# Value products of a head pair issued one step later, right behind the next pair's scores

### What does this kernel compute?

```
q, k, v, ... = split(rms_norm(x) @ w_in)
o_n = softmax(q_n k_n^T * scale + bias_n) v_n          # n = 0..3, 4 heads each, 256 tokens
y   = o_n @ w_branch[n]                                # 256 -> 1024
g_n = sigmoid(h @ w_gate + b_gate)
x   = x + (sum_n g_n * y_n) @ w_o
x   = x + square(relu(rms_norm(x) @ w_ff1)) @ w_ff2
```

### What does the change do?

`values` of a pair moves from the odd step behind `turn_prob` to the even step after it, between the `scores` of the pair after next and the `turn_prob` of the next pair. ScalarE's copy of the transposed probabilities stays at its step, which gets a name of its own (`TURNED`), and `heads_hi` and `heads_lo` move one step later with the products. The first three `("y", n)` chunks move one gate chunk later, from steps 15, 19 and 23 to 16, 20 and 24. No instruction is added or taken away.

```diff
-Y_AFTER = {3 * n + 6: n for n in range(NB - 1)}
+Y_AFTER = {3 * n + 7: n for n in range(NB - 1)}
...
-SCORES, SOFTMAX, TURN, VALUES, HEAD_OUT = 8, 9, 10, 11, 12
+SCORES, SOFTMAX, TURN, TURNED, VALUES, HEAD_OUT = 8, 9, 10, 11, 12, 13
...
                     for i in pair_heads(HEAD_OUT, s):
                         heads_hi(i, l)
-                    for i in pair_heads(VALUES, s):
+                    for i in pair_heads(TURNED, s):
                         probT_evac(i, l)
...
                     for j2 in pairs_at(SCORES, s):
                         scores(j2, l)
+                    for j2 in pairs_at(VALUES, s):
+                        values(j2, l)
                     for i in pair_heads(TURN, s):
                         turn_prob(i, l)
-                    for j2 in pairs_at(VALUES, s):
-                        values(j2, l)
```

### What does the profiler show before the change?

How to read it: one execution, slowest core, us unless ns; L and a number is a source line. 1 busy time by engine, 2 the same in 40 slices (tenths; PEclk the granted TensorE clock), 3 DMA queues, 4 the chain that set the end, 5 groups by cost and what they waited for, 6 DMA issues and landing times.

```text
span 830.8 us, 14799 instructions
## 1 busy us (share of the span) xinstructions
PE 816.9 (98%) x5763; PEld 749.1 (90%) x5763; DVE 544.4 (66%) x805; ACT 409.6 (49%) x698; POOL 45.7 (5%) x81
## 2 busy tenths in 40 slices
PE   7999999999999999999999999999999999999996
PEld 6999979999899999999899999799988999999995
DVE  6687676865776665555767675687665865555663
ACT  6356655655454444333464475575545544333442
POOL 1420000000010000000013100000000100000000
PEclk9999999999999999999999999999999999999999
DMA  8976534536347555566546755334353665566541
GB/s 248 227 233 198 158 120 135 150 105 204 101 156 237 169 174 178 200 202 199 170 128 194 241 167 177 116 102 153 126 177 104 212 199 178 197 202 198 170 137 50
DMA packets 100851, 141.09 MB, mean 170 GB/s; under 512 B 4797, under 2 KB 87041, under 8 KB 100801
## 3 DMA queue, kind: packets, MB, share of 16 engines
q1 hardware_dynamic: 99296, 137.12, 52.1%
q0 software_dynamic: 1216, 3.17, 1.7%
q10 hardware_dynamic: 288, 0.11, 0.1%
HBM read 139.33 MB, written 1.05 MB: 169 GB/s over the span
## 4 chain that ended last, share of the span: by engine, by line
PE 93%; DVE 3%; ACT 1%; issue 1%; POOL 1%; DMA 1%; POOLq 0%; ACTq 0%; DVEq 0%
PE bank_w L1190 20%; PE bank_w L1192 19%; PE bank_w L1191 19%; PE bank_acc L1190 8%; PE bank_acc L1191 8%; PE bank_acc L1192 8%; PE bank_acc L1286 2%; PE bank_o L1315 2%; PE bank_acc L1298 2%; DVE w_lo L810 2%; DMA cst<-in_table 1%; PE bank_x L1263 0%; PE bank_x L1268 0%; POOL rstd L498 0%; PE bank_x L1259 0%
## 5 line engine op out<-in xcount | busy, mean ns | idle before, releaser
L810 DVE TENSOR_TENSOR w_lo<-raw,w_hi 128x1024 fp32r<-128x1024 f32 (+1 forms) x256 | 309.0, 1255 | 49.6 <-ACT w_hi L575 49.5
L1190 PE MATMUL bank_w<-act_hi,w_hi 128*128 128x256 f32 x1008 | 287.9, 286 | 0.0
L1192 PE MATMUL bank_w<-act_hi,w_lo 128*128 128x256 f32 x1008 | 285.8, 283 | 0.0
L1191 PE MATMUL bank_w<-act_lo,w_hi 128*128 128x256 f32 x1008 | 285.2, 283 | 0.0
L575 ACT ACTIVATE w_hi<-raw 128x1024 fp32r<-128x1024 f32 (+1 forms) x256 | 257.0, 1060 | 26.7 <-DMA raw<-in_w_gate 12.9
L1190 PEld LDWEIGHTS bank_w<-act_hi,w_hi 128*128 128x128 f32 x1008 | 191.6, 190 | 6.9 <-ACT big L696 3.5
L1191 PEld LDWEIGHTS bank_w<-act_lo,w_hi 128*128 128x128 f32 x1008 | 190.9, 189 | 1.8 <-issue 0.5
L1192 PEld LDWEIGHTS bank_w<-act_hi,w_lo 128*128 128x128 f32 x1008 | 191.2, 190 | 0.0
L704 ACT ACTIVATE part_hi<-big 128x512 fp32r<-128x512 f32 x32 | 20.3, 633 | 194.2 <-DVE big L1038 191.5
L1190 PE MATMUL bank_acc<-w_hi,part_hi 128*128 128x512 f32 x256 | 100.3, 392 | 0.0
L1191 PE MATMUL bank_acc<-w_lo,part_hi 128*128 128x512 f32 x256 | 100.3, 392 | 0.0
(11 more groups left out here) (180 smaller groups left out, 938.5 us busy)
## 6 DMA issues: line engine op xcount, KB each, us to landing
raw<-in_w_ff SPq DMA_DIRECT2D x128, 512.0 KB, 4.7
raw<-in_w_gate SPq DMA_DIRECT2D x64, 512.0 KB, 4.7
raw<-in_w_in SPq DMA_DIRECT2D x32, 536.0 KB, 5.5
raw<-in_w_o SPq DMA_DIRECT2D x16, 512.0 KB, 4.5
raw<-in_w_branch SPq DMA_DIRECT2D x16, 256.0 KB, 4.5
raw<-in_w_branch SPq DMA_DIRECT2D x8, 512.0 KB, 4.6
xs<-in_x SPq DMA_DIRECT2D x2, 512.0 KB, 4.6
out_y<-big SPq DMA_DIRECT2D x4, 256.0 KB, 2.1
```

Of the source, the lines that this page charges most:

```text
L810: nc.vector.tensor_tensor(half_view(w_lo, c, hf), raw_half(c, hf), f32(half_view(w_hi, c, hf)), ALU.subtract).then_inc(w_lo_ready, 1)
L1190: nc.tensor.matmul(dst, s_hi, m_hi, start=first, stop=False)
L1191: nc.tensor.matmul(dst, s_hi, m_lo, start=False, stop=False)
L1192: ins = nc.tensor.matmul(dst, s_lo, m_hi, start=False, stop=last)
```

### What were the times without the change?

| | us |
|---|---|
| median of three runs | 831.93 (lowest 831.73, highest 832.6) |
| the profiled execution, its own time | 832.6 |
| its span in the trace | 830.8 |
| TensorE (PE) busy | 816.9, 98% of the span |
| VectorE (DVE) busy | 544.4, 66% |
| ScalarE (ACT) busy | 409.6, 49% |
| PE idle before instructions, first load aside: on DVE act_lo, tmp, big | 1.0, 0.9 (two waits), 0.4 |

### What was predicted before the run?

TensorE, busy in 98% of the span, was taken to bound the kernel. 831.9 us less 2.1 saved plus 2.1 for the last pair's stalls, with perhaps some tenths back, gave 831.6 us, between 829.7 and 833.2.

### What happened to the run time?

The kernel now needs 0.55% more time.

The changed kernel takes 836.62 us (median of six, 836.0 to 837.37) against 831.98 for the kernel before: a ratio of 1.0055, 95% interval [1.0042, 1.0068]. It is slower by 4.6 us, where no change was forecast. The profiled execution took 836.39 us, its span is 834.6.

A forecast was written before the change was run, and what follows sets the result against it.

The forecast's parts named there:

- a moved group counts only by what it costs to enter and leave it: Value products on TensorE, busy in 98% of the span: standing alone, a group costs about 0.25 us beyond its own work.
- expected no new wait there: Earlier branch chunks: a gate chunk stays between and the other engines have room, so no new wait.
- The wait of the last pair: Before the last branch chunk, ScalarE's copy and VectorE's remainder lie uncovered: 1.0 us a layer, 2.0 to 2.1 us in all.
- Some tenths that were hoped for from VectorE's branch work: TensorE's 0.9 us of waits for VectorE's branch work: perhaps some tenths back, as that work gets an even step to itself.
- The gain: Value products between scores and transposes: seven pairs per layer get a neighbour, two layers save 2.1 us, at best 3.5.
- Seven times 0.15: Per layer, seven pairs each save 0.25 less 0.10 us, as two changes of 0.10 replace one beside scores and transposes.
- 0.25 us for a group's entering and leaving the full array: Between gate matmuls, ten matmuls take 1.45 us against 1.20 at 0.12 us each; the rest is the group's cost alone.
- The rival that going from row halves to column halves costs as much as going out to the full array and back: Scores beside value products: 0.25 us, nothing saved, stalls alone count, 834.0 us; slower by over 0.2% had chance 0.11.

### Why was the prediction wrong?

- **Main cause.** Moving the value products took away work that had been hiding copies of ScalarE and VectorE at three places in each layer, and TensorE now stands idle there: 1.02 us before the last branch chunk, which now stands right behind the products of the last pair of heads, and, at two places, 0.58 and 0.97 us between two small jobs of mixer 3 that write the one bank `bank_x` in turn. With the last pair's products put back and the small jobs moved apart, so that a chunk or an attention group stands between every two, all three waits are gone and the kernel takes 830.9 us instead of 836.6.

- **The step that failed: "a moved group counts only by what it costs to enter and leave it".** It was drawn from TensorE being busy in 98% of the span, and it puts at nothing what the group had covered where it stood. The prediction counted such cover at one place, the last pair. For the rest it looked at the earlier branch chunks alone, and expected no new wait there since the other engines have room. None came there. But the small jobs behind the old places of pairs 2 and 4 have to wait for a copy of 0.49 or 0.59 us out of the bank; before the change about 1.0 us of value products stood in between and covered it. With the small jobs alone moved apart, and every value product as in the change, the time fell from 836.6 to 833.1 us. Busy shares of 66% (VectorE) and 49% (ScalarE) say that an engine has time, not that its answer is there in time: by the rows of ScalarE about 0.3 of the 0.97 us are the copy standing behind a tanh (begun at 154.39 us, 0.33 after the job's end, before the change 0.03 after it).

- **The wait of the last pair was foreseen, and its size held.** The prediction gave 1.0 us a layer; the traces show 1.02 and 1.01, and the last pair's products put back alone brought 834.1 us, with that wait gone. By the times that is 2.6 us, by the first layer's trace 0.99 us, so 2.0 for two layers; the intervals of the two ratios, 0.1% each way, hold both. Some tenths that were hoped for from VectorE's branch work did not come: TensorE waits 0.9 us for it before and after.

- **The gain was real but mis-sized: 2.1 us forecast, 1.4 measured** (832.3 to 830.9 us with the three waits repaired). It had been read at a pair whose scores take 64 rows and applied to seven pairs of heads. Between such scores and the transposes the group costs 1.01 us instead of 1.21 alone, a gain of 0.20. That holds for pairs 0, 1 and 3. Behind scores of 96 rows the group adds 1.16 us (3.69 less 2.53), so pair 5 gains 0.05. Pair 6 has only transposes beside it and also adds 1.16: from the last matmul in front to the first gate matmul behind 2.08 us (191.59 to 193.67), before without it 0.92 (191.88 to 192.80). Together that is 0.70; the first layer with the three waits repaired is 0.69 us shorter than before. So pairs 2 and 4, which had stood between small jobs and not between gate matmuls, gain nothing together. Seven times 0.15 had been forecast.

- **What a change of the array's split costs.** The forecast gave each of the eight matmuls of a group 0.12 us, the distance of two gate matmuls, and so found 0.25 us for a group's entering and leaving the full array. The trace of the kernel before shows another order: the value products start two at a time, 0.01 us apart, and in the middle of the group the next two follow after 0.22 us. Their own work is then about 0.87 us, an estimate of four such distances, and entering and leaving cost about 0.34 us alone (1.21), 0.29 behind scores of 96 rows (1.16) and 0.14 behind scores of 64 rows (1.01). The forecast took the same 0.12 us for the scores, so the error fell out of the difference, and that 0.15 us came near the 0.20 of three pairs is in part luck. The Trainium skill, "TensorEngine Tiling (Array Packing)", Key Properties, says that changing the tiling mode drains TensorE; the trace agrees with a cost at the change, 0.21 us from the last gate matmul to the first value product (198.45 to 198.66) where two gate matmuls stand 0.12 apart. The change from fp32r to float32 is not the cause: eight float32 transposes on the full array between gate matmuls show no such step (0.12 us from the last matmul in front, 191.88, to the first transpose, 192.00). The rival that going from row halves to column halves costs as much as going out to the full array and back is excluded behind scores of 64 rows (1.01 against 1.21 us); behind 96 rows it nearly holds.

- **Moving the branch chunks costs nothing by itself.** Moved alone, they leave the time at 832.15 us and bring no wait. In the whole change one of them leaves its place to a gate chunk, whose tanh is the one that stands in front of a copy.

- **The sum.** In the first layer, from the first scores to the last branch chunk, the changed kernel takes 140.46 us, and 137.65 with the last pair's products put back and the small jobs moved apart. These 2.81 us are what the three lost covers cost, of which 2.57 are shown as idle. Less the gain of 0.69 it makes the 2.12 us that the changed kernel is slower by in the first layer; the second loses 2.11. That is 4.2 us together, against 4.6 measured by the times (3.5 to 5.7 by the interval).

### What carries over to other kernels?

Before a group of instructions is moved on an engine that is always busy, look at what stood on either side of it: if the instruction behind waits for another engine's answer to the instruction in front, the group was the cover, and its own cost comes back as a wait when it leaves. Look for single buffers that a chain of small jobs passes through, and for a consumer that stands right behind the group's new place. A cost that is read at one place is applied only to places with the same neighbours: here three of seven pairs gained 0.20 us, two 0.05, and the last two together nothing.

### What was not expected of the hardware?

An idle time in the trace understates a wait of TensorE: before the last branch chunk 1.02 us are shown, while by the starts it is 1.09 (2.10 against 1.01). With the products of pairs 2, 4 and 7 put back, a small job that waits for VectorE has 0.34 shown and 0.49 by the starts, behind a gate matmul whose modelled end lies 0.28 us after its start, though the next could have started after 0.12. And the same eight value products cost 1.21 us between two gate matmuls, 1.16 behind scores of 96 rows and 1.01 behind scores of 64 rows: what a group costs to enter and leave depends on which work it stands beside. Not every narrow job pays: transposes of 64 columns among transposes of 128 stand 0.11 us apart like the others (88.25 to 88.57 in the kernel before).
